# Inference step of a trunk layer: 45 of 66 transposes of 128 tokens x 1024 features moved from TensorE to transfers

### Which function is being tuned?

```python
def layer(h, p, conv_hist, pool_hist, pos, ...):
    hn = rmsnorm(h, g_mix)
    proj = hn @ w_in                       # 1024 -> 3072
    hA, bA, cA, zA, vB, zB = jnp.split(proj, ...)
    yA, new_conv = short_conv_mixer(hA, bA, cA, zA, conv_hist, conv_w, conv_b)
    yB, new_pool = pooling_mixer(vB, zB, pool_hist, pos, pool_w, pool_scale)
    h = h + jnp.concatenate([yA, yB], axis=-1) @ w_out
    gate = jax.nn.sigmoid(rmsnorm(h, g_ple) @ w_ple_gate)
    h = h + (p @ w_ple) * gate
    return h, new_conv, new_pool
# run_trunk: one layer, then rmsnorm(h, g_final)
```

### What was edited?

The normed x blocks of tiles 3 to 8 (q from 12 to 32, 21 blocks) and the h blocks of tiles 1 to 6 (q from 4 to 27, 24 blocks) are transposed by `dma_start_transpose`, issued by ScalarE, each one transfer of 128x1024 bf16 from SBUF to SBUF. TensorE's transposes, the waits for `TR` and VectorE's copies fall away for these. The x transfer is issued after `conv0` of the step, the h transfer right behind `cast_h`. The other 12 x blocks, the halo and the other 9 h blocks stay on TensorE.

```diff
...
             return s_stg[view_of[w]]
+        def n_by_dma(q):
+            return tile_of[q] >= 3
+        def o_by_dma(q):
+            return q0[1] <= q < q0[LAST]
+        def n_dmas(r, q):
+            return len([p for p in range(q) if p % 2 == r and n_by_dma(p)])
+        def o_dmas(q):
+            return len([p for p in range(q) if o_by_dma(p)])
+        def o_on_pe(q):
+            return len([p for p in range(q) if not o_by_dma(p)])
+        def wait_hn_free(e, q):
+            if n_by_dma(q - 2):
+                e.wait_ge(d_tn[q % 2], 16 * n_dmas(q % 2, q - 1))
+            else:
+                e.wait_ge(pe_tn, q - 1)
+        def wait_hb_free(e, q):
+            if o_by_dma(q - 1):
+                e.wait_ge(d_to, 16 * o_dmas(q))
+            else:
+                e.wait_ge(pe_to, o_on_pe(q))
         bank_no, bank_free = {}, []
...
                     use_bank(("hA", n, 1), (v_hu, c + 1))
-                if n >= 4 and n in tr_at:
+                if n >= 4 and n in tr_at and not n_by_dma(tr_at[n]):
                     use_tr(("N", tr_at[n]), (v_nT, tr_at[n] + 1))
...
                     use_tr(("N", tr_at[n]), (v_nT, tr_at[n] + 1))
-            if n in w_at:
-                use_tr(("O", w_at[n]), (v_oT, w_at[n] + 1))
+            if n in w_at and not o_by_dma(w_at[n]):
+                use_tr(("O", w_at[n]), (v_oT, o_on_pe(w_at[n] + 1)))
         def bank(*name):
...
             def gate(q):
-                e.wait_ge(v_oT, q + 1)
+                if o_by_dma(q):
+                    e.wait_ge(d_to, 16 * o_dmas(q + 1))
+                else:
+                    e.wait_ge(v_oT, o_on_pe(q + 1))
                 if q == 0:
...
                     if c == 0:
-                        e.wait_ge(v_nT, q0[i + 1])
+                        if n_by_dma(q0[i]):
+                            for r in range(2):
+                                e.wait_ge(d_tn[r], 16 * n_dmas(r, q0[i + 1]))
+                        else:
+                            e.wait_ge(v_nT, q0[i + 1])
                     if n == 0:
...
                             proj(take("hA", n, r), winA, c, r, hnTh, HALO, pe_hA)
-                    if n >= 4 and n in tr_at:
+                    if n >= 4 and n in tr_at and not n_by_dma(tr_at[n]):
                         n_transposes(tr_at[n])
...
                         n_transposes(tr_at[n])
-                if n in w_at:
+                if n in w_at and not o_by_dma(w_at[n]):
                     o_transposes(w_at[n])
...
                     junk = hn[q % 2][:, :]
-                    e.wait_ge(pe_tn, q - 1)
+                    wait_hn_free(e, q)
                     e.wait_ge(pe_th, 1)
...
                 if q >= 1:
-                    e.wait_ge(pe_to, q)
+                    wait_hb_free(e, q)
                 for hf in range(2):
                                  func=AF.Copy).then_inc(a_hb, 1)
+            def transpose_n(q):
+                i = tile_of[q]
+                j = q - q0[i]
+                e.wait_ge(a_hn1, q - 3)
+                e.wait_ge(pe_b, 8 * (i - 1))
+                e.dma_start_transpose(out=hnT[i % 2][:, :, j * 128:(j + 1) * 128],
+                                      in_=hn[q % 2][:, :]).then_inc(d_tn[q % 2], 16)
+            def transpose_h(q):
+                e.wait_ge(a_hb, 2 * q + 2)
+                e.wait_ge(pe_g, 2 * q)
+                e.dma_start_transpose(out=hbT[:, :, :], in_=hb[:, :]).then_inc(d_to, 16)
             def square2(q):
...
                     conv0(n)
+                if n >= 4 and n in tr_at and n_by_dma(tr_at[n]):
+                    transpose_n(tr_at[n])
                 if n in g_at:
...
                     cast_h(w_at[n])
+                    if o_by_dma(w_at[n]):
+                        transpose_h(w_at[n])
                 if n < NU:
...
             def copy_hbT(q):
-                e.wait_ge(pe_to, q + 1)
+                e.wait_ge(pe_to, o_on_pe(q + 1))
                 if q >= 1:
...
                 if n - 1 in w_at:
-                    copy_hbT(w_at[n - 1])
+                    if not o_by_dma(w_at[n - 1]):
+                        copy_hbT(w_at[n - 1])
                     stat2(w_at[n - 1])
...
                 if n < NU:
-                    if n >= 4 and n in tr_at:
+                    if n >= 4 and n in tr_at and not n_by_dma(tr_at[n]):
                         copy_hnT(tr_at[n])
```

More of the change, by code:

```diff
@@ L115, in build @@
         d_gfin, d_icnt = sem("d_gfin"), sem("d_icnt")
+        d_tn, d_to = [sem(f"d_trN{i}") for i in range(2)], sem("d_trO")
         d_statep, d_states = sem("d_statep"), sem("d_states")
```

### What does the profiler show before the change?

The page is one execution under the profiler, slowest core; times in us unless marked ns, Lnnn a source line. Parts: engine busy times, 40 slices in busy tenths (PEclk is TensorE's granted clock), DMA queues, the critical chain, the costliest instruction groups (busy, mean ns, idle before and its releaser), DMA issues.

```text
span 731.7 us, 11830 instructions; the slowest of 8 cores (719.7 to 731.7 us)
## 1 busy us (share of the span) xinstructions
PE 655.9 (90%) x3515; PEld 318.6 (44%) x3584; DVE 364.5 (50%) x635; ACT 351.5 (48%) x582; POOL 277.0 (38%) x311
## 2 busy tenths in 40 slices
PE   1778766799999999999999999999999999998873
PEld 1334323344444444444444444444444444454531
DVE  3376425345554555555555544555455544554432
ACT  4366415355555555555455555555555444453431
POOL 2152604433264225422643365334543254225231
PEclk9999987899999999999999999999999999999997
DMA  8999166812232223222222203121311121114201
GB/s 248 290 335 282 48 201 180 258 59 87 87 116 87 86 88 115 87 87 87 103 100 87 79 38 125 78 87 58 115 58 58 59 87 59 59 59 96 63 31 57
DMA packets 32525, 80.26 MB, mean 110 GB/s; under 512 B 12480, under 2 KB 13248, under 8 KB 32464
## 3 DMA queue, kind: packets, MB, share of 16 engines
q1 hardware_dynamic: 32464, 79.51, 32.4%
HBM read 62.02 MB, written 17.48 MB: 109 GB/s over the span
## 4 chain that ended last, share of the span: by engine, by line
PE 80%; issue 4%; DMA 4%; DVE 3%; POOL 3%; ACT 3%; SPq 2%; DVEq 0%; ACTq 0%; POOLq 0%
PE PB L359 42%; PE PB L428 16%; PE PB L416 14%; DMA xn<-xp 4%; PE PB L442 4%; PE TR L378 4%; POOL xo L934 1%; POOL woutb L938 1%; PE PB L371 1%; PE PB L403 1%; ACT th L529 1%; SPq L1071 1%; SPq L1015 0%; ACT hb L521 0%; DVE hbT L687 0%
## 5 line engine op out<-in xcount | busy, mean ns | idle before, releaser
L359 PE MATMUL PB<-hnT,winA 128*128 128x512 bf16 (+1 forms) x1117 | 241.4, 370 | 7.1 <-DVE tB L772 5.2
L883 POOL TENSOR_TENSOR st<-st,nh 128x1 f32<-128x1 f32 x99 | 56.0, 566 | 281.7 <-DVE st L662 156.8
L359 PEld LDWEIGHTS PB<-hnT,winA 128*128 128x128 bf16 x1120 | 105.4, 100 | 118.5 <-issue 14.3
L428 PE MATMUL PB<-wgb,hbT 128*128 128x512 bf16 x496 | 117.4, 389 | 10.9 <-DVE hbT L687 6.3
L416 PE MATMUL PB<-woutb,yT 128*128 128x512 bf16 x501 | 117.9, 379 | 2.2 <-DVE yT L783 0.8
L359 PE MATMUL PB<-hnT,winB 128*128 128x512 bf16 (+1 forms) x572 | 119.6, 361 | 0.2
L934 POOL TENSOR_TENSOR xo<-xo,th 128x1024 f32<-128x1024 f32 x33 | 77.6, 2352 | 55.3 <-DVE th L701 50.2
L428 PEld LDWEIGHTS PB<-wgb,hbT 128*128 128x128 bf16 x528 | 51.2, 100 | 68.0 <-issue 15.3
L359 PEld LDWEIGHTS PB<-hnT,winB 128*128 128x128 bf16 x576 | 53.7, 98 | 60.4
L416 PEld LDWEIGHTS PB<-woutb,yT 128*128 128x128 bf16 x528 | 51.4, 98 | 62.3 <-issue 0.9
L694 DVE TENSOR_TENSOR xo<-PB,xo 128x512 f32<-128x512 f32 x66 | 45.4, 691 | 66.4 <-PE PB L416 66.4
(11 more groups left out here) (95 smaller groups left out, 651.7 us busy)
## 6 DMA issues: line engine op xcount, KB each, us to landing
xn<-xp SPq DMA_DIRECT2D x32, 512.0 KB, 5.6
xo<-xp SPq DMA_DIRECT2D x32, 512.0 KB, 3.4
yp<-xo SPq DMA_DIRECT2D x32, 512.0 KB, 2.6
xo<-w_in SPq DMA_DIRECT2D x9, 512.0 KB, 9.3
pin<-ppT SPq DMA_DIRECT2D x8, 512.0 KB, 5.2
yT<-w_in SPq DMA_DIRECT2D x6, 512.0 KB, 9.3
xo<-w_gate SPq DMA_DIRECT2D x6, 512.0 KB, 6.3
th<-w_in SPq DMA_DIRECT2D x3, 512.0 KB, 11.0
```

What stands on the lines that cost most here:

```text
L359: mm = e.matmul(dst[:, 0:n], lhsT=wts[:, c, k, r * 128:(r + 1) * 128], rhs=src[:, k, 0:n], start=(k == 0), stop=(k == 7))
L428: mm = e.matmul(b[:, :], lhsT=hbT[:, k, :], rhs=wgb[:, k, hf * 512:(hf + 1) * 512], start=(k == 0), stop=(k == 7))
L883: e.tensor_tensor(out=col, in0=col, in1=nh[:, :], op=ALU.pow).then_inc(done, 1)
```

### How long did it take before?

| | |
|---|---|
| time, median of 3 runs | 731.52 us |
| the profiled execution: time | 733.23 us |
| the profiled execution: span of the slowest core (core 0) | 731.7 us |
| the 8 cores' spans | 719.7 to 731.7 us |
| granted TensorE clock, as a share of full speed, core 0 | 0.97 |
| busy: TensorE, its weight loads | 655.9 us (90%), 318.6 us (44%) |
| busy: VectorE, ScalarE, GpSimd | 364.5 (50%), 351.5 (48%), 277.0 us (38%) |
| share of TensorE in the chain that ended last | 80%, of it the transposes (L378) 4% |
| 16 DMA engines, mean over the span | 110 GB/s |

### What happened to the run time?

Run time went down by 2.5%.

The changed kernel takes 714.8 us, the middle of 714.39 and 715.15, against a median of 731.51 us over four runs of the kernel before. The ratio on record is 0.9746 with an interval of 0.9709 to 0.9784, so 18.6 us less (16 to 21). The two medians alone are 16.7 us apart, a quotient of 0.977, which lies in that interval too. Two other runs of the changed kernel (751.45 and 829.74 us) had one die at a lower clock than the other and are left out, as are such runs of the other kernels.

A forecast was written before the change was run, and what follows sets the result against it. The prediction took TensorE to bound the stretch where the change acts: 45 x 0.60 = 27 us off 731.5 would give 704.5 us, and some 3 us for late landings made it 708 us, range 701 to 785.

The forecast's parts named there:

- the landing: h transfer into the gate product: about 4.9 us of room from rounding, landing estimated at 3 to 5 us, just fits.
- The main cause: TensorE bounds the stretch where the change acts, busy 99.47 of 100 us, so removed transposes save 27 us on the path.
- all 45 blocks in full steps: All 45 moved blocks were said to lie in steps like 300 to 400 us, where TensorE is full.
- the 0.60 us term: On TensorE, each group of h or x transposes removed frees 0.60 us; 45 of them make 27 us.
- late landings: Transfers arriving late for their products: some 3 us taken off the gain.
- The issue on ScalarE: Two transfer issues a step on half-busy ScalarE, a few tenths of a microsecond each, costing nothing.
- The way to the other side: Slow transposing transfer or held ScalarE queue makes the gate wait in 24 steps: 8 us landing gives 779 us; slower 0.42.

### Why was the prediction right in direction and forecast too large a gain?

The forecast was 708 us, 23.5 less than before, with a range of 701 to 785. The kernel takes 714.8, a gain of 18.6 us by the ratio. The direction was in part luck: the forecast gave it 0.50 against 0.42 for a slower kernel, as it had no row of a transposing transfer, and its estimate for the landing, 3 to 5 us in a room of 4.9, left both ways open.

**The main cause, right.** TensorE sets the time where the change acts, and the gain is the time of the transposes that left its stream. With the transfers kept and equal dead transposes put back on TensorE at all 45 places, the kernel took 734.98 us beside 734.21 for the kernel before (ratio 1.0006, interval 0.9991 to 1.0021). VectorE's 45 copies and the waits for the PSUM tile, which fell away too, were worth nothing.

The forecast placed all 45 blocks in full steps. That holds for 44. The last h block moved is followed by projections of the 128-token tile, which are short: its transfer lands late on every core, and its step takes the 16.8 us that it took before (17.2 on the slowest core), where it takes 15.95 with neither transposes nor transfer.

**The step that failed: the size of the 0.60 us term.** The forecast took 0.60 us for each group of eight transposes, 27 us for 45. That is the distance of the weight loads: 356.81 for the transposes' first, 357.41 for the first of the next product. But a load starts ahead of its product, and not by the same amount everywhere: the transposes' first load is 0.21 us ahead, that of the product behind them 0.06. The products themselves start at 357.02 and 357.47 in the kernel before:

```profile
357.02 0.61 PE L378 MATMUL TR<-idb,hb 128*128 128x128 bf16 x8
...
357.47 3.62 PE L359 MATMUL PB<-hnT,winA 128*128 128x512 bf16 x16
```

A group costs 0.45 us, 56 ns for one transpose of 128 columns; a product of 512 columns costs 3.45 / 16 = 216 ns, close to four times as much. The same slip could be seen from the loads alone: behind a transpose group the next 16 loads start 3.30 us before the following group (357.41 to 360.71), where elsewhere a group of 16 takes 3.45. The step length gives the same number: 19.24 us with both groups, 18.79 with one (h alone moved, 724.69 us), 18.34 with none. 45 x 0.45 = 20.2 us where 27 were forecast, and that lies in the interval of the measured gain, 16 to 21 us.

The Trainium skill's page "TensorE: Matmul & The Clock Gate", section "Wait — 56ns, not 53.3ns?", states start-to-start distances of 55.6 ns for 128 columns and 215.7 ns for 512 at the full clock. This trace agrees at a granted clock of 1.00, with 56 and 216 ns, transposes included.

**The landing, right, and better than allowed for.** The forecast gave the h transfer 4.9 us from the rounding to the gate product and estimated 3 to 5 us. It had 352.96 - 347.96 = 5.0 us, and the median landing is 3.1 us from issue. For late landings 3 us were taken off. A kernel with neither transposes nor transfers took 713.98 us, ratio 0.9739 against 0.9746. From the third start of the gate product to the 28th, with all 45 groups between them, it was 20.5 us shorter than the kernel before; the changed kernel was 19.3 to 19.7 us shorter on seven cores and 18.6 on the slowest. So the transfers cost 0.8 to 1.2 us, most of it at the last h block, and 1.9 on the slowest core. That core also had one late landing in the middle, where the issue itself took 2.80 us and not 1.25 (at 439.82): TensorE waited 0.48 us, and part of that came back in the next step. The two errors pulled opposite ways, 6 to 7 us too much gain and 1 to 2 us too much loss. What is left between 708 and 714.8 lies outside this stretch and wasn't traced to a cause.

**The issue on ScalarE, mis-sized and harmless.** The forecast spoke of a few tenths of a microsecond for each issue. Each takes 1.25 us of ScalarE's queue, 1.53 us of idle before the copy of V. ScalarE's own work is 54.89 of 100 us, which doesn't count the issues; two of them in a step of 18.34 us are another 14 of 100, and there is still room. What depends on that copy, GpSimd's window sums, still ends ahead of its use:

```profile
355.34 0.69 DVE L821 SCALAR_TENSOR_TENSOR tB<-sB,VP 128x512 bf16<-128x512 f32 x1 [1.20 <-POOL sB L980]
...
357.50 0.38 PE L435 MATMUL PB<-tB,pwb 128*128 128x512 bf16 x1
```

VectorE writes the pooled block until 356.03, and TensorE takes it at 357.50.

**The way to the other side was real.** The forecast's strongest rival was a landing too late for the gate in each of 24 steps. It happened in one or two steps on each core and not in the others, by 1.8 us of margin. With the h transfer issued 2.3 us later in ScalarE's order, behind the copy of V, the square and the silu, all 24 came late, TensorE waited 24.6 us for them, and the kernel took 743.6 us, more than before the change.

### What carries over to other kernels?

To price work that leaves a full TensorE, take the distance of the starts of the products and not of their weight loads, and check it against the columns streamed: here 0.45 and not 0.60 us for eight transposes of 128 columns. Moving transposes to transfers paid here because TensorE was full and the block wasn't wanted at once: from the rounding to the use there must be room for the issue wait and the landing, here 0.13 and 3.1 us of 5.0. Look at the steps at the edges too: where the products behind the block were short, the transfer won nothing. Issue the urgent transfer ahead of the other work of its engine's queue, since 2.3 us of delay turned a gain of 18.6 us into a loss of 9.5.

### What did the runs show of the hardware?

- A transposing transfer of 128x1024 bf16 within SBUF holds ScalarE's queue for 1.25 us, on single issues for up to 2.80; the ordinary 512 KB store of y on SyncE's queue shows 0.35 us (at 350.45).
- It keeps the DMA engines busy for longer than its bytes would suggest. ScalarE's queue moved 11.80 MB in 10.8% of 713.5 us, which is 77 us of all 16 engines, or 153 GB/s while they work at it; SyncE's queue moved 79.51 MB in 33.9%, 242 us, or 329 GB/s. The packets are 11.80 MB / 47,520 = 248 bytes on the first and 2,449 on the second. The Trainium skill's page "Advanced Engine Details and Errata", section "X-Bar Transpose (TRN2)", states that transposing DMAs on trn2 are as fast as regular ones. Here they run at about half the rate of this kernel's plain transfers, which go to and from HBM. The figure isn't fixed: with the h blocks alone moved it was 6.29 MB in 4.9% of 721.6 us, 178 GB/s, and with equal dead transposes kept on TensorE at all 45 places 11.80 MB in 9.2% of 733.1 us, 175 GB/s.
- ScalarE's 45 issues and a DMA share of 0.46 in the place of 0.25 slowed TensorE's products not at all: 463 weight loads in 100 us with the transfers and without.
